# Three edits to the order of a two-layer backbone kernel: weight splits ahead of the norm windows, decay work behind the z projection, and a norm spread in two matmuls

## The chip, the cores and the metric

The kernel runs on one core of a Trainium2 chip. The metric is the device time of one execution in microseconds (us); the time of a version is the median of its runs.

## The reference

Two layers of a hybrid backbone are run over 128 context tokens and 512 latent tokens (640 in all) with a width of 1024. Each layer has three sub-layers, so six in all (s = 0 to 5), and every sub-layer has the same frame:

```python
hf = rmsnorm(x, norm_pre) * (1 + scale) + shift      # scale, shift, gate: SiLU(cond) @ w_mod + b_mod
f  = F(hf)                                           # SwiGLU (s = 0, 2, 3, 5), attention (1), Mamba-2 SSD (4)
x  = x + c * gate * rmsnorm(f, norm_post)            # c = 0.5 for SwiGLU, 1 for the mixers
```

SwiGLU is `(silu(h @ w_gate) * (h @ w_up)) @ w_down` with 2816 hidden columns. The SSD mixer projects to z, x, B, C and dt, takes `dt = softplus(dt_raw + dt_bias)`, forms decays `exp(cumsum(dt * a))` in chunks of 128 tokens, scans forward and backward, multiplies by `silu(z)` and normalises. All is fp32.

## The kernel before

Activations lie transposed: 128 features on the partitions, tokens along the free axis, in KD = 8 blocks. The 640 tokens are two halves of C = 320 (h = 0 and 1).

**Units.** Every projection is cut into units: one output block of 128 features, for one half or for both. A unit runs through nk blocks of the contraction (8, or 11 in the down projections `dnA` and `dnB`). Each block takes three fp32r matmuls of 320 columns per half, because activations and weights are each split into a high and a low part (`xh`, `xl`; `wh`, `wl`): line 1577. A half unit has 24 or 33 matmuls, a full one 48 or 66. Each engine walks the same list `units` in its own program; inside an engine the order is that of the program, and semaphores join them.

**Weights.** SyncE loads the raw tile of a unit into one of two buffers `raw`, once the tile two units earlier has been split. ScalarE's `high` (line 696) rounds it into `wh`, VectorE's `low` (line 1017) writes raw - high into `wl`. There are SPLITS = 3 slots for the split tiles. At the top of iteration u ScalarE runs `high(units[u + 2])`, which waits until `unit_done` has counted unit u - 1. VectorE runs `low(units[u + 2])` in iteration u; where it stands there is what the first edit changes.

**Norm windows.** Where a sub-layer ends and the next begins, the units are half units: the last projection runs L0 (half 0, eight units), then L1 (half 1), and the first projection of the next sub-layer runs F0 (half 0, ten units), then F1 (half 1). `window0` puts the post-norm, the update of x and the next pre-norm of half 0 under the units of L1; `window1` puts those of half 1 under the units of F0. A norm goes like this: ScalarE squares the blocks, GpSimd adds some of them, TensorE sums over the partitions with matmuls against ones (`total`, line 1499), ScalarE takes the root (`root`, line 729), VectorE takes the reciprocal and multiplies it into the identity, giving `dg` (`spread`, lines 1028 to 1031), TensorE multiplies ones by `dg` so that the factor stands in PSUM on all partitions (`spread`, line 1518), and VectorE scales with it (`update`, lines 1041 to 1048; `normed`, line 1054). ScalarE then writes `xh` (line 735) and VectorE `xl` (`lows`, line 1062). The first unit of F0 or F1 waits block by block for its `xl`.

Where TensorE takes each step is written out by unit and tenth of a unit, and VectorE's steps by unit:

```python
POST_SPREAD = {0: (1, 0), 1: (1, 2)}
PRE_SPREAD = {0: (4, 4), 1: (6, 5)}
PRE_SCALE = {0: 4, 1: 6}
NORMED = {0: {4: (0,), 5: (1,), 6: (2,), 7: (3,)}, 1: {6: (0,), 7: (1,), 8: (2,), 9: (3,)}}
```

So the pre-norm factor of half 0 is spread in unit 4 of L1 and that of half 1 in unit 6 of F0. The last pair of `lows` of half 1 comes in the iteration of F1's first unit. In `F0` of the SwiGLU sub-layers VectorE also forms the hidden activations after every odd unit (`ht`, `hh`, `hl`, lines 1435 to 1439), from the SiLU that ScalarE takes after every even one (line 964). In sub-layer 4 the first projection is z (`sz`, ten blocks in F0 and F1, then the other six as full units, `szB`, with the dt projection `sdt` between them); ScalarE takes its SiLU (line 989), scales it (line 991) and issues its spill to memory (line 994).

**Decays.** Under `szB` the decay tables of the scan are made, by steps that bear the unit's number m. In m = 0 ScalarE takes an exponential and a logarithm for the softplus (lines 855, 857), VectorE does the rest and ends with `tick` (line 1215), and TensorE transposes the result at the start of unit 2 (line 1698). In m = 3 TensorE sums da at the unit's start, ScalarE takes the exponentials `wdt` and `cd` (lines 867, 868), and TensorE writes to the same banks at the start of unit 4 (line 1709). In m = 4 ScalarE takes `ec` (line 871), for the start of unit 5 (line 1723). In m = 5 ScalarE copies the rows (line 876), VectorE forms `rk_rows` and `lk` (lines 1247 to 1253), and TensorE needs that in the middle of the first unit of `sx`, the next projection (line 1723 again).

Of the kernel before, what the change touches and what calls it, by code (L numbers as in the profile page):

```python
# [8 lines left out]
ALU = mybir.AluOpType  # L9
# [7 lines left out]
C = T // 2  # L17
# [157 lines left out]
def build(nc, d, subs):  # L175
    phases = [p for s in subs for p in phases_of(s)]
    units = units_of(phases)
# [18 lines left out]
    with ctx:  # L196
        def sb(name, shape, dt=F32):
            return ctx.enter_context(nc.sbuf_tensor(name, shape, dt))
# [9 lines left out]
        wh = sb("wh", [128, SPLITS, KMAX * 128], F32R)  # L208
        wl = sb("wl", [128, SPLITS, KMAX * 128], F32R)
        nbuf = sb("nbuf", [128, 6 * C])  # L210
        dg = sb("dg", [128, 2, C])
        mod = sb("mod", [128, 2 * MT, 2])
        bmod = sb("bmod", [128, 2 * MT, 2])
        npre = sb("npre", [128, 6, KD, 2])
# [3 lines left out]
        ones = sb("ones", [128, 128])  # L218
# [208 lines left out]
        def bc_last(ap, n):  # L427

            return ap.rearrange("p (a o) -> p a o", o=1).to_broadcast([ap.shape[0], ap.shape[1], n])

        def bc_mid(ap, n):

            return ap.rearrange("p (o b) -> p o b", o=1).to_broadcast([ap.shape[0], n, ap.shape[1]])
# [254 lines left out]
        def _(act):  # L688
# [161 lines left out]
            def decays(m):  # L850

                A = nc.scalar.activation
                if m == 0:
                    act.wait_ge(sp_dve, 1)
                    A(ex[0:64, :], neg[0:64, :], ACT.Exp).then_inc(sp_act, 1)
                    act.wait_ge(sp_dve, 2)
                    A(sp_ln[0:64, :], up[0:64, :], ACT.Ln).then_inc(sp_act, 1)
                    act.wait_ge(ssd_in, 64)
                    A(arow, arow, ACT.Exp).then_inc(sp_act, 1)
                    nc.scalar.copy(identr, ident)  # L860
                    nc.scalar.copy(tmaskr, tmask)
                if m == 2:
                    act.wait_ge(dt_floor, 1)
                    A(lndt[:, :, :], lndt[:, :, :], ACT.Ln).then_inc(ln_done, 1)
                if m == 3:
                    act.wait_ge(dec_sum, 1)
                    A(wdt[:, :, :, :], P[:, 6, 0:320].rearrange("p (w j h) -> p w j h", w=2, j=BLK), ACT.Exp).then_inc(dec_exp, 1)
                    A(cd[:, :, :], P[:, 7, 0:320].rearrange("p (j h) -> p j h", j=BLK), ACT.Exp).then_inc(dec_exp, 1)
                if m == 4:
                    act.wait_ge(dec_sum, 2)  # L870
                    A(ec[:, :, :, :], P[:, 6, 0:320].rearrange("p (w j h) -> p w j h", w=2, j=BLK), ACT.Exp).then_inc(dec_exp, 1)
                if m in (5, 6):
                    act.wait_ge(rows_sum, m - 4)
                    if m == 6:
                        act.wait_ge(rows_done, 1)
                    nc.scalar.copy(hi_rows.bitcast(F32R), flat(3)[:, 0:T]).then_inc(rows_hi, 1)
# [62 lines left out]
            for u in units:  # L939
                p, s = u.p, u.p.s  # L940
                if u.u + 2 < len(units):
                    high(units[u.u + 2])
                where, i = u.place
                if p.name == "ain" and not where:
                    prepare(i - AHEAD)
                if where == "L0" and i:
                    post_square(s, 0, units[p.u0 + i - 1], i - 1)
                    post_factor(s, i - 1)
                if where == "L1":
                    window0(s, i, (p.name, s))  # L950
                if where == "F0" and s:
                    last = phases_of(s - 1)[-1].name
                    window1(s, i, (last, s - 1))
                if s == 2 and p.name == "guA" and u.u == p.u0 + 2 * AHEAD:

                    act.wait_ge(sc_in, 64)
                    for c in range(2):
                        nc.scalar.activation(sc[c][:, :], sc[c][:, :], ACT.Silu).then_inc(silu_c, 1)
                if p.name in ("guA", "guB") and u.n % 2 == 0:

                    if u.event >= 2:
                        act.wait_ge(hh_done, u.event - 1)
                    act.wait_ge(unit_done, u.u + 1)
                    nc.scalar.activation(tokens(sg[:, u.event % 2, :], u), acc(u), ACT.Silu).then_inc(sg_done, 1)  # L964
                elif p.name == "sx":
                    q, n = u.u - p.u0, u.n
                    b = q % 2
                    act.wait_ge(unit_done, u.u + 1)
                    act.wait_ge(conv_done, q + 1)
                    nc.scalar.copy(pad[:, b, 2:2 + CTX], acc(u)[:, 0, 0:CTX])  # L970
                    nc.scalar.copy(pad[:, b, CTX + 6:C + 6], acc(u)[:, 0, CTX:C])
                    nc.scalar.copy(pad[:, b, C + 6:T + 6], acc(u)[:, 1, :]).then_inc(pad_done, 1)
                    if n == 20:

                        for i in range(4):
                            act.wait_ge(z_out[i], 16 * len(z_units[i::4]))
                    act.wait_ge(conv_done, q + 3)
                    nc.scalar.activation(xs[:, n, 0:CTX], cv[:, b, 0:CTX], ACT.Silu)
                    nc.scalar.activation(xs[:, n, CTX:T], cv[:, b, CTX + 4:T + 4], ACT.Silu).then_inc(xs_done, 1)
                elif p.name in ("sz", "szB"):  # L980
                    if p.name == "szB":
                        decays(u.n)
                    i, n = z_units.index(u), p.w0 + u.n
                    if i >= 4:
                        act.wait_ge(z_out[i % 4], 16 * (i // 4))
                    act.wait_ge(ssd_in, 64)
                    act.wait_ge(unit_done, u.u + 1)
                    z = tokens(zb[:, i % 4, :], u)
                    nc.scalar.activation(z, acc(u), ACT.Silu).then_inc(freed["act"], len(u.hs))
                    act.wait_ge(freed["act"], u.freed)  # L990
                    nc.scalar.activation(z, z, ACT.Copy, scale=gvec[:, n:n + 1]).then_inc(z_scaled, 1)
                    act.wait_ge(z_scaled, i + 1)
                    c0, c1 = C * u.hs[0], C * u.hs[-1] + C
                    act.dma_start(d["zspill"][n][:, c0:c1], zb[:, i % 4, c0:c1]).then_inc(z_out[i % 4], 16)
                if p.name == "sx" and u.u == p.u0:
                    decays(6)
                if p.name == "ain" and u.u == p.u1 - 1:
                    attention(p)
                if p.name == "sx" and u.u == p.u1 - 1:
                    scan()  # L1000
# [5 lines left out]
        def _(dve):  # L1006
# [13 lines left out]
            def spread(kind, s, h):  # L1020

                if kind == POST and s == 4:

                    dve.wait_ge(tot_done[h], norm_no(kind, s) + 1)
                    dve.wait_ge(g_eps, 1)
                    V.scalar_tensor_tensor(r3[:, h, 1, :], norm_total(kind, s, h), 1.0 / D, ey[:, h, :], ALU.mult, ALU.add).then_inc(g_var[h], 1)
                dve.wait_ge(rt_done[h], norm_no(kind, s) + 1)
                me(V.reciprocal(r3[:, h, 1, :], r3[:, h, 0, :]))
                me.wait()
                V.tensor_tensor(dg[:, h, 0:256].rearrange("p (b c) -> p b c", b=2), bc_mid(ident, 2), bc_last(r3[:, h, 1, 0:2], 128), ALU.mult)  # L1030
                V.tensor_scalar(dg[:, h, 256:C], ident[:, 64:128], r3[:, h, 1, 2:3], None, ALU.mult).then_inc(dg_done[h], 1)

            def update(s, h, pair):

# [343 lines left out]
            def pre_factor(s):  # L1378

                m0 = SHIFT[s]  # L1380
                with_bias(m0, 2 * KD)
                V.scalar_tensor_tensor(ga[:, :, :], mod[:, m0 + KD:m0 + 2 * KD, :], 1.0, npre[:, s, :, :],
                                       ALU.add, ALU.mult).then_inc(fac_ready, 1)
# [18 lines left out]
            for u in units:  # L1402
                p, s, n = u.p, u.p.s, u.n
                where, i = u.place
                if where == "L0" and i == 0:
                    post_factor(s)
                    if s < last_sub:
                        pre_factor(s + 1)
                if where == "L1":
                    window0(s, i)  # L1410
                if where == "F0" and s:
                    window1(s, i)
                if where == "F1" and i == 0 and s:
                    lows(s, 1, KD - 2)
                    lows(s, 1, KD - 1)
                if u.u + 2 < len(units):
                    low(units[u.u + 2])
                if p.name == "ain" and not where:
                    prepare(i - AHEAD)
                if p.name == "sx" and u.u == p.u0:  # L1420
# [72 lines left out]
        def _(pe):  # L1493
# [21 lines left out]
            def spread(kind, s, h):  # L1515
                scale = norm_scale(kind, s, h)
                pe.wait_ge(dg_done[h], norm_no(kind, s) + 1)
                nc.tensor.matmul(scale, ones[:, :], dg[:, h, :], start=True, stop=True).then_inc(rb_ready[h], 1)

            def window0(s, place):  # L1520

# [460 lines left out]
```

## Time and profile before

| | |
|---|---|
| three runs | 3044.41, 3049.11, 3050.82 us (median 3049.11) |
| the profiled execution, its own time | 3044.41 us |
| its span, first to last instruction | 3042.6 us |
| mean granted TensorE clock | 0.986 of full speed |
| TensorE, VectorE, ScalarE, GpSimd busy | 94%, 59%, 34%, 9% |

The profile gives, for one execution, every instruction's start and duration on its engine (PE is TensorE, DVE VectorE, ACT ScalarE, POOL GpSimd) and, where an engine stood idle, which instruction released it. Times in a timeline are us from the start of the span.

### The profile page before, as it was taken

How to read it: one execution, taken by the hardware profiler on the slowest of the kernel's cores; microseconds unless marked ns; L12 is line 12 of the kernel's file. 1: busy time of each engine (PE TensorE's matmuls, PEld its weight loads, DVE VectorE, ACT ScalarE, POOL GpSimd, SP SyncE). 2: the span in 40 equal slices, each digit the busy share in tenths (PEclk: the TensorE clock that was granted, in tenths of full speed). 3: DMA queues.
4: the chain of work that ended last, by engine and by line, in shares of the span. 5: the costliest groups of instructions: out<-in, count | busy, mean ns of one | idle time of the engine just before them, and what ended most of it. 6: DMA issues, size and time to landing. Idle time of an engine off the chain costs nothing.

```text
span 3042.6 us, 47607 instructions
## 1 busy us (share of the span) xinstructions
PE 2857.1 (94%) x19634; PEld 2735.5 (90%) x19634; DVE 1803.7 (59%) x2715; ACT 1042.5 (34%) x1684; POOL 282.9 (9%) x233
## 2 busy tenths in 40 slices
PE   2999999997789999999999999999878899999998
PEld 1999999986579999999999999999845599999997
DVE  7566665755657555657665646457777737532334
ACT  2411114444765211135211125653323425311123
POOL 1000002100010000011000002000037611000002
PEclk9999999999999999999999999999999999999999
DMA  5444544421033543443453434622211133322233
GB/s 192 143 153 169 163 154 141 135 90 44 22 98 120 162 149 125 152 149 115 155 160 123 152 111 129 178 82 70 90 45 29 39 105 110 121 88 65 77 101 114
DMA packets 105176, 351.40 MB, mean 115 GB/s; under 512 B 11008, under 2 KB 27648, under 8 KB 104576
## 3 DMA queue, kind: packets, MB, share of 16 engines
q1 hardware_dynamic: 99328, 339.30, 34.8%
q10 hardware_dynamic: 5632, 9.05, 0.9%
q8 instruction: 156, 2.56, 0.4%
q14 instruction: 60, 0.49, 0.1%
HBM read 337.69 MB, written 10.62 MB: 114 GB/s over the span
## 4 chain that ended last, share of the span: by engine, by line
PE 79%; DVE 10%; ACT 4%; issue 3%; POOL 2%; DMA 1%; DVEq 0%; ACTq 0%; SPq 0%; POOLq 0%
PE P L1577 72%; DVE cv L1467 3%; ACT pb L807 1%; DVE st L1147 1%; PE P L1499 1%; DVE wl L1017 1%; POOL nbuf L604 1%; PE P L1816 1%; DMA mraw<-wmod_d 1%; ACT wh L696 1%; PE P L1745 1%; PE P L1781 1%; PE P L1601 1%; POOL mraw L623 1%; DVE xl L1062 1%
## 5 line engine op out<-in xcount | busy, mean ns | idle before, releaser
L1577 PE MATMUL P<-xh,wh 128*128 128x320 f32 x4016 | 1017.9, 313 | 6.3 <-DVE xl L1359 4.2
L1577 PE MATMUL P<-xl,wh 128*128 128x320 f32 x4016 | 1006.4, 310 | 0.0
L1577 PE MATMUL P<-xh,wl 128*128 128x320 f32 x4016 | 1006.2, 310 | 0.0
L696 ACT CAST wh<-raw 128x1024 fp32r<-128x1024 f32 (+1 forms) x431 | 483.2, 1121 | 1022.6 <-PE P L1577 851.6
L1017 DVE TENSOR_TENSOR wl<-raw,wh 128x1024 fp32r<-128x1024 f32 (+1 forms) x431 | 567.3, 1316 | 322.8 <-ACT wh L696 322.4
L1577 PEld LDWEIGHTS P<-xh,wh 128*128 128x128 f32 x4016 | 696.8, 189 | 15.7 <-issue 11.8
L1577 PEld LDWEIGHTS P<-xl,wh 128*128 128x128 f32 x4016 | 696.6, 189 | 1.1 <-issue 0.2
L1577 PEld LDWEIGHTS P<-xh,wl 128*128 128x128 f32 x4016 | 696.8, 188 | 0.0
L1577 PE MATMUL P<-hh,wh 128*128 128x320 f32 x1408 | 381.5, 312 | 0.0
L1577 PE MATMUL P<-hl,wh 128*128 128x320 f32 x1408 | 378.6, 309 | 0.0
L1577 PE MATMUL P<-hh,wl 128*128 128x320 f32 x1408 | 378.6, 310 | 0.0
L604 POOL TENSOR_TENSOR nbuf<-nbuf 128x320 f32<-128x320 f32 x108 | 148.5, 1378 | 2363.1 <-ACT nbuf L711 2363.1
L1577 PEld LDWEIGHTS P<-hh,wh 128*128 128x128 f32 x1408 | 250.6, 188 | 0.6
L1577 PEld LDWEIGHTS P<-hl,wh 128*128 128x128 f32 x1408 | 250.5, 188 | 0.6
L1577 PEld LDWEIGHTS P<-hh,wl 128*128 128x128 f32 x1408 | 250.5, 188 | 0.0
L1435 DVE TENSOR_TENSOR ht<-P,sg 128x640 f32<-128x640 f32 (+1 forms) x108 | 75.7, 700 | 270.3 <-issue 166.6
L964 ACT ACTIVATE sg<-P 128x640 f32<-128x640 f32 (+1 forms) x108 | 65.6, 608 | 461.8 <-PE P L1577 461.7
L1107 DVE SCALAR_TENSOR_TENSOR nbuf<-mraw,sc 128x1024 f32<-128x1024 f32 x128 | 156.4, 1222 | 74.2 <-PE P L1577 73.1
L1107 DVE SCALAR_TENSOR_TENSOR mraw<-mraw,sc 128x1024 f32<-128x1024 f32 x144 | 177.2, 1231 | 0.0
L1453 DVE COPY ft<-P 128x640 f32<-128x640 f32 (+1 forms) x56 | 40.8, 728 | 202.6 <-PE P L1577 202.6
L1499 PEld LDWEIGHTS P<-ones,nbuf 128*128 128x128 f32 x504 | 71.0, 214 | 35.1 <-DMA x<-x_d 16.4
L1499 PE MATMUL P<-ones,nbuf 128*128 128x1 f32 x504 | 70.6, 261 | 31.2 <-ACT nbuf L711 25.0
(228 smaller groups left out, 2390.2 us busy)
## 6 DMA issues: line engine op xcount, KB each, us to landing
raw<-wgu_d SPq DMA_DIRECT2D x216, 512.0 KB, 3.6
mraw<-wmod_d SPq DMA_DIRECT2D x144, 512.0 KB, 3.5
raw<-wdB_d SPq DMA_DIRECT2D x64, 704.0 KB, 4.1
raw<-wdA_d SPq DMA_DIRECT2D x32, 704.0 KB, 5.3
raw<-ain_d SPq DMA_DIRECT2D x28, 512.0 KB, 3.5
raw<-sz_d SPq DMA_DIRECT2D x26, 512.0 KB, 3.8
raw<-sx_d SPq DMA_DIRECT2D x24, 512.0 KB, 3.5
raw<-aout_d SPq DMA_DIRECT2D x16, 512.0 KB, 3.5
```

The source lines that it names most:

```text
L604: G.tensor_tensor(sq_slot(h, 0), sq_slot(h, 0), sq_slot(h, k), ALU.add).then_inc(ssq_add[h], 1)
L623: G.tensor_tensor(m, m, eb, ALU.add).then_inc(em_add, 1)
L696: nc.scalar.copy(wh[:, u.u % SPLITS, 0:n], raw[:, u.u % 2, 0:n]).then_inc(hi_done, 1)
L807: nc.scalar.activation(pb[:, i % 2, h, 0:job.n], score(job)[:, h, :], ACT.Exp, bias=st[:, 1, q, h:h + 1], scale=1.0 if job.kind[0] == "n" ...
L964: nc.scalar.activation(tokens(sg[:, u.event % 2, :], u), acc(u), ACT.Silu).then_inc(sg_done, 1)
L1017: V.tensor_tensor(wl[:, u.u % SPLITS, 0:n], raw[:, u.u % 2, 0:n], wh[:, u.u % SPLITS, 0:n].bitcast(F32), ALU.subtract).then_inc(lo_done, 1)
L1107: V.scalar_tensor_tensor(products if c == 0 else w, w, 1.0, sc[c][:, :], ALU.mult, ALU.mult, accum_out=mod[:, t, c:c + 1]).then_inc(mod_ma ...
L1435: V.tensor_tensor(t, acc(u), tokens(sg[:, e % 2, :], u), ALU.mult).then_inc(freed["dve"], 2 * len(u.hs))
L1453: V.tensor_copy(tokens(ft[:, n, :], u), acc(u)).then_inc(freed["dve"], len(u.hs))
L1467: ins = V.scalar_tensor_tensor(cv[:, b, :], src, w[:, k:k + 1], cv[:, b, :], ALU.mult, ALU.add)
L1499: ins = nc.tensor.matmul(norm_total(kind, s, h)[:, b:b + 1], sq_slot(h, k)[:, c0:c0 + 128], ones[:, 0:1], start=start and b == 0, stop=sto ...
L1577: ins = nc.tensor.matmul(P[:, u.banks[i], 0:C], w[:, u.u % SPLITS, k * 128:(k + 1) * 128], m[:, k, C * h:C * h + C], start=(k == 0 and w i ...
```

## The change

1. In VectorE's loop over the units, `low(units[u.u + 2])` moves from behind `window0`, `window1` and the first `lows` of F1 to ahead of them.
2. In ScalarE's loop, the `decays` step of a `szB` unit moves from ahead of the SiLU, the scaling and the spill of z to behind them.
3. `dg` has three blocks of 128 columns, written by one VectorE operation, of which the third is read from column 64 on. TensorE spreads it with two matmuls of 256 and 64 columns, where one of 320 stood.

```diff
-        dg = sb("dg", [128, 2, C])
+        dg = sb("dg", [128, 2, 3, 128])
...
                 elif p.name in ("sz", "szB"):
-                    if p.name == "szB":
-                        decays(u.n)
                     i, n = z_units.index(u), p.w0 + u.n
...
                     act.dma_start(d["zspill"][n][:, c0:c1], zb[:, i % 4, c0:c1]).then_inc(z_out[i % 4], 16)
+                if p.name == "szB":
+                    decays(u.n)
...
-                V.tensor_tensor(dg[:, h, 0:256].rearrange("p (b c) -> p b c", b=2), bc_mid(ident, 2), bc_last(r3[:, h, 1, 0:2], 128), ALU.mult)
-                V.tensor_scalar(dg[:, h, 256:C], ident[:, 64:128], r3[:, h, 1, 2:3], None, ALU.mult).then_inc(dg_done[h], 1)
+                V.tensor_tensor(dg[:, h, :, :], bc_mid(ident, 3), bc_last(r3[:, h, 1, :], 128), ALU.mult).then_inc(dg_done[h], 1)
...
+                if u.u + 2 < len(units):
+                    low(units[u.u + 2])
                 if where == "L1":
                     window0(s, i)
...
                     lows(s, 1, KD - 1)
-                if u.u + 2 < len(units):
-                    low(units[u.u + 2])
...
-                nc.tensor.matmul(scale, ones[:, :], dg[:, h, :], start=True, stop=True).then_inc(rb_ready[h], 1)
+                nc.tensor.matmul(scale[:, 0:256], ones[:, :], dg[:, h, 0:2, :].rearrange("p b c -> p (b c)"), start=True, stop=True)
+                nc.tensor.matmul(scale[:, 256:C], ones[:, :], dg[:, h, 2, 64:128], start=True, stop=True).then_inc(rb_ready[h], 1)
```

## Rows read from the trace of the kernel before

**Rows 1.** The page, busy us (share of the span) and instructions per engine.
```profile
PE 2857.1 (94%) x19634; PEld 2735.5 (90%) x19634; DVE 1803.7 (59%) x2715; ACT 1042.5 (34%) x1684; POOL 282.9 (9%) x233
```

**Rows 2.** List of waits: who waited for whom, us in total, times, longest.
```profile
ACT wh L696 <- PE P L1577: 851.6, 216, 8.6
...
DVE wl L1017 <- ACT wh L696: 322.4, 174, 6.4
...
PE P L1577 <- DVE wl L1017: 1.1, 1, 1.1
```

**Rows 3.** Timeline, L1 of sub-layer 2: start, us, engine, line, operands [idle before, releaser].
```profile
1388.01 1.50 PE L1499 MATMUL P<-ones,nbuf 128*128 128x1 f32 x12 [1.02 <-POOL nbuf L604]
...
1390.58 1.38 ACT L696 CAST wh<-raw 128x1408 fp32r<-128x1408 f32 x1 [0.77 <-PE P L1577]
...
1391.48 0.25 DVE L1031 TENSOR_SCALAR dg<-cst,r 128x64 f32<-128x64 f32 x1
...
1392.09 0.70 PE L1518 MATMUL P<-dg,ones 128*128 128x320 f32 x2
...
1394.00 1.62 DVE L1017 TENSOR_TENSOR wl<-raw,wh 128x1408 fp32r<-128x1408 f32 x1
```

**Rows 4.** Timeline, F0 units 6 to 9 of sub-layer 3.
```profile
1436.81 1.04 ACT L696 CAST wh<-raw 128x1024 fp32r<-128x1024 f32 x1
...
1438.31 0.70 PE L1518 MATMUL P<-dg,ones 128*128 128x320 f32 x2
...
1439.05 1.00 DVE L1054 SCALAR_TENSOR_TENSOR ft<-x,ga,P 128x320 f32<-128x320 f32 x2 [1.30 <-PE P L1518]
...
1442.14 0.44 ACT L964 ACTIVATE sg<-P 128x320 f32<-128x320 f32 x1
...
1453.30 1.01 DVE L1062 SCALAR_TENSOR_TENSOR xl<-ft,mod,xh 128x320 fp32r<-128x320 f32 x2
```

**Rows 5.** Timeline, F0 units 6 and 7 of sub-layer 4.
```profile
1916.84 0.70 PE L1518 MATMUL P<-dg,ones 128*128 128x320 f32 x2
...
1918.24 1.06 ACT L696 CAST wh<-raw 128x1024 fp32r<-128x1024 f32 x1 [0.45 <-ACT zb L991]
...
1920.12 0.42 ACT L989 ACTIVATE zb<-P 128x320 f32<-128x320 f32 x1
...
1921.59 1.05 ACT L696 CAST wh<-raw 128x1024 fp32r<-128x1024 f32 x1 [0.45 <-ACT zb L991]
```

**Rows 6.** Timeline, `szB` of sub-layer 4.
```profile
1976.24 0.74 ACT L855 ACTIVATE ex<-neg 64x640 f32<-64x640 f32 x1 [1.71 <-DVE neg L1197]
...
1982.40 0.71 ACT L989 ACTIVATE zb<-P 128x640 f32<-128x640 f32 x1
...
1984.42 1.05 ACT L696 CAST wh<-raw 128x1024 fp32r<-128x1024 f32 x1 [0.45 <-ACT zb L991]
...
1986.07 0.06 DVE L1215 MEMSET tick<- 128x1 f32 x1
...
1986.38 0.49 PE L1698 MATMUL P<-cst,dtr 64*128 64x64 f32 x5 [0.21 <-DVE tick L1215]
...
2000.23 0.43 ACT L868 ACTIVATE cd<-P 128x320 f32<-128x320 f32 x1
...
2015.53 0.88 DVE L1247 TENSOR_SCALAR rk_rows<-P,scst 128x640 f32<-128x640 f32 x1
...
2018.01 0.61 DVE L1253 TENSOR_SCALAR rk_rows<-rk_rows,scst 128x640 f32<-128x640 f32 x1
```

**Rows 7.** Chain that ended last, in order of time, around sub-layer 3: start, us, what.
```profile
1370.82 0.54 PE P L1518 x2
...
1424.14 0.56 PE P L1499 x6
```

**Rows 8.** Two readings at 530 us: the timeline, and engines' busy us, clock, DMA.
```profile
529.41 1.50 PE L1499 MATMUL P<-ones,nbuf 128*128 128x1 f32 x12 [1.02 <-POOL nbuf L604]
...
530.00:535.00 5.00, 5.00 (x27) 5.00 (x27) 1.17 (x4) 2.01 (x3) 0.76 (x1) 0.66 0.00 2
```

## The prediction

> **What bounds the kernel now.** I read the page first, then the chain of waits, the list of waits, the timelines of the stretches that the diff touches, and busy time with granted clock in stretches of 5 us. TensorE is busy 94% of 3042.6 us [rows 1], and on the chain that ended last nearly everything is its matmuls of line 1577. So a new wait of TensorE is paid in full, and work on other engines costs only where TensorE, or the loop of VectorE and ScalarE in `sx`, waits for it.
>
> The split of the weights couples three engines. ScalarE's `high` of iteration u makes `wh` of unit u+2 and cannot begin before unit u-1 has ended (851.6 us of such waits); VectorE's `low` of iteration u waits for that `high` (322.4 us) [rows 2]. So inside a window `low` cannot end earlier than the previous unit's end plus one `high` plus one `low`. Before, the window work stood ahead of that.
>
> **Part 1: `low` ahead of the windows, first half (L1, place 4).** In sub-layer 2, unit L1-3 ends just before 1390.58, where `high` (1.38 us) starts. VectorE takes the reciprocal and ends `dg` at 1391.73, without `high`; TensorE takes it at 1392.09 and did not wait [rows 3]. After the change VectorE must wait for `high` (1391.96) and run `low` (1.62 us in the same rows) before the reciprocal: 1393.6, plus 0.8 for reciprocal and `dg`, is 1394.4. TensorE arrives at 1392.2 and waits 2.2 us. With 8 row blocks the same sum is 1.05 + 1.22 + 0.8 less 1.3 us of matmuls ahead of the wait: 1.8 us. There are five such places (sub-layers 0 to 4): 10 us. Bounds: 6, where TensorE comes late at half clock (below), and 11. I take 10, plus 1 for the chain of squares ahead of it: two updates (1.65 us each) now stand behind a `low` that waits, so the last evacuation and the GpSimd additions that TensorE already waits 1.02 us for [rows 3] come up to 0.4 us later. 11 us.
>
> **Second half (F0, place 6).** `high` runs from 1436.81 to 1437.86, `low` would end at 1439.05 and `dg` at 1439.9. TensorE is there at 1438.35 [rows 4]: 1.5 us.
>
> What is late next is more than the stall. VectorE scales pair 0 at 1440.65 (TensorE's spread to the first scaling took 0.74 us). Pair 1 now stands behind `low` of F0-7, which waits for `high` of F0-7, which ScalarE runs after the SiLU of F0-6, with its table load, at F0-6's end: SiLU ends at 1444.0, `high` at 1445.05, `low` at 1446.2. Before, pair 1 was scaled and pair 0's low parts written while VectorE waited for that `high`. From 1446.2 on come pair 1 with pair 0's lows (1.9), the three `ht` operations (1.3), `low` (1.2), pair 2 (1.9); another ScalarE step (pair 2's `xh`, SiLU, `high`) puts F0-9's `low` at 1453.6 to 1454.8; pair 3 and `ht` end at 1457.9, F1-0's `low` at 1459.1, the last two lows at 1460.05. TensorE's F1-0 needs them for k = 6 and 7. Before, they ended at 1454.3 (1453.30 + 1.0), and TensorE came to k = 7 at 1438.9 + 105 matmuls of 0.147 = 1454.3: there was no slack at all. So this half costs 1460.05 - 1454.3 = 5.7 us, stall at the spread included. Three transitions have this form (into sub-layers 2, 3 and 5): 17 us.
>
> Into sub-layer 1 nothing has a SiLU, and the same count gives 1.5 and 0.9: 2.4 us. Into sub-layer 4 ScalarE scales and spills z between `root` and `high`: `high` starts only at 1918.24, TensorE is at the spread at 1916.84 [rows 5]. `dg` is then ready at 1918.24 + 1.05 + 1.22 + 0.85 = 1921.4, a stall of 4.5. After it every pair costs one turn of `xh` (1.0), z (1.5), `high` (1.05), `low` (1.15) and scaling (0.6), 5.3 us against 3.5 of TensorE: `high` at 1925.3, 1930.6, 1935.9, last lows at 1944.4. F1-0 ends at 1944.85; before it ended about 1933.3: 11.5 us in all. Second halves together 31 us. Bounds: 10.5 (only the stalls at the spread, everything later hidden) and 36 (each turn 0.5 longer).
>
> What it could gain: weight tiles are hardly ever late, TensorE waited 1.1 us for `wl` in the whole span [rows 2]. I count nothing.
>
> **Part 2: ScalarE's `decays` behind z.** The 16-column stage `szB` has six units of 48 matmuls, 7.04 us each. From SiLU to ScalarE's next instruction is 2.02 us (1982.40 to 1984.42), and it starts 0.1 after the unit's end [rows 6].
> - decays(0): exponential ended at 1976.98, `tick` came 9.1 us later (a 4.1 us reciprocal is in between), TensorE asked for it at 1986.17 and waited 0.21 [rows 6]. Now the exponential follows unit 0's end (1979.17): + 0.1 + 2.02 + table load 1.28 + 0.74 = 1983.3; `tick` at 1992.4. New wait 6.2 - 0.2 = 6.0 us.
> - decays(3): two exponentials (0.77) whose result TensorE asks for directly at the unit's end: 0.1 + 2.02 + 1.28 + 0.77 = 4.2 us. Before they had ended at 2000.66, inside unit 3 [rows 6].
> - decays(4): 0.1 + 2.02 + 1.28 + 0.44 = 3.8 us.
> - decays(5): copy 0.68, then 3.1 us on VectorE (2015.53 to 2018.62): ready 6.0 us after the unit's end. TensorE asks 24 matmuls later (3.55): 2.4 us.
> Sum 16.4 us. The `sx` stage behind it is a loop of VectorE and ScalarE that starts with the end of its first unit, so it moves by the same amount. z freed earlier gives nothing: no wait of TensorE for its buffers is among the waits. Bounds 10 (half of the first wait hidden) and 18.
>
> A table load stands here at 1.28 us and the next ACTIVATE follows within 0.02 (2.02 us from 1982.40 holds none; the sums above use 1.28). The Trainium skill, "ScalarE: Activation LUTs", section "What ACT_TABLE_LOAD costs", adds a drain of about 1.38 us to each switch. By that the three new switches on the path would make 16.4 into about 20.5; this trace shows no such drain behind a load, so the sum goes by 1.28.
>
> **Part 3: `dg` in one operation, spread in two matmuls.** VectorE: the 64-column operation (0.25 [rows 3]) goes and the other grows by 128 columns: nothing, and nothing waits on the difference once `low` stands ahead. TensorE: one fp32 matmul is two passes, 0.54 us for 320 columns, 0.27 each; 64 columns would be 0.054 each, but a pass with its own weight load and one column takes 0.56 / 6 = 0.093 [rows 7]. So at least 2 x 0.04 = 0.08, at most 2 x 0.093 = 0.19 more, times 24: 2 to 4.5 us. I take 2.
>
> **The clock.** In 530 to 535 us the granted clock is 0.66: half speed for 3.4 us, right behind the 1.02 us gap at 529.4; the same gap at 1388.01 was followed by none [rows 3, 8]. Each fall costs (1 - 0.66) x 5 = 1.7 us. Nine of the new waits are over 2.3 us (four in `szB`, four at F1-0, the spread into sub-layer 4); I count a fall for each, and for a third of the ten shorter ones: 12 x 1.7 = 20 us. Bounds 0 and 32.
>
> **Sum.** 11 + 31 + 16.4 + 2 + 20 = 80 us. On the profiled execution's 3044.4 us (span 3042.6) that is 3125; it is the fastest of the three runs, 4.7 below the median 3049.1, so I put the median at 3128, about 2.6% slower.
>
> **Rivals.**
> - A: the cascade behind the spread is absorbed; only the stalls at the places of the spread count. 11 + 10.5 + 16.4 + 2 + 12 of clock = 52: about 3101. For it: VectorE is only 59% busy. Against: before, the last lows arrived with no slack.
> - B: TensorE's clock does not fall behind the new waits: 60 us, 3109. For it: the gap at 1388.01 without one.
> - C: faster. Mechanism: `low` first frees `raw` earlier, the next weight load leaves earlier, and the L1 windows, where TensorE now loses 1.02 us three times and about 2 us twice, close up: 7 us at most, 3042. It decides only if `high` of the iteration has already ended when VectorE arrives, so that `low` never waits; the 322.4 us of waits speak against it.
> - D: no change: ScalarE and VectorE run ahead of TensorE everywhere. Rows 3 and 6 speak against it: the `dg` and `tick` were ready 0.4 us before they were used or later.
>
> **Chances.** Forecast (cascade, falls of the clock) 0.60, A 0.15, B 0.17, C 0.04, D 0.04. The measurement tells 0.2% (6 us) from no change. Slower 0.92, same 0.04, faster 0.04. The range takes in A less its smallest bounds and the forecast with all falls: 3088 to 3152.
>
> **What would show it.** TensorE waits for `dg` ten times more, 1 to 2 us each and once 4.5; for `xl` at each F1-0; for `tick`, `cd`, `ec` and `rk_rows` in `szB`, 6, 4, 4 and 2.5 us. 48 matmul passes more of 64 columns, each under 0.1 us. Many short pieces at half clock. The prediction is wrong if `low` in L1-4 and F0-6 ends before TensorE's spread, or if F1-0 runs without a gap.

## The result, and the profile after

The changed kernel takes 3146.01 us (median of 6 runs, 3144.38 to 3148.43). The kernel before takes 3047.61 beside it (3044.41 to 3052.22). The ratio is 1.0322, with a 95% interval of 1.0308 to 1.0335: 98 us, or 3.2%, slower. The forecast was 3128, with a range of 3088 to 3152. One of the four executions of edit 1 alone (below) ran at a granted clock of 0.75 and took 3593.43 us, where the other three took 3108.35 to 3111.45; it is left out of that kernel's ratio.

The page of the changed kernel (span 3142.1 us) has the line that answers to [rows 1]:

```profile
PE 2897.6 (92%) x19682; PEld 2769.1 (88%) x19682; DVE 1799.8 (57%) x2691; ACT 1039.8 (33%) x1684; POOL 302.3 (10%) x233
```

TensorE has 48 matmul passes more, as counted. But it is also busy 40.5 us longer, and 48 short passes cannot take that: the same matmuls ran slower, at a lower clock. The other 59 us of the 99.5 us in span are idle time of TensorE.

The list of waits of the changed kernel shows who caused it. It has the rows that answer to [rows 2], and below it six that the kernel before had not, or had smaller:

```profile
DVE wl L1017 <- ACT wh L696: 405.5, 215, 14.6
...
PE P L1517 <- DVE dg L1030: 58.1, 13, 28.9
...
PE P L1577 <- DVE xl L1061: 19.2, 9, 3.6
...
PE P L1698 <- DVE tick L1214: 6.5, 1, 6.5
...
PE P L1709 <- ACT cd L868: 5.6, 1, 5.6
...
PE P L1723 <- ACT ec L871: 5.2, 1, 5.2
...
PE P L1723 <- DVE rk_rows L1252: 3.8, 1, 3.8
```

The row for `dg` stood in the kernel before as follows:

```profile
PE P L1518 <- DVE dg L1031: 40.6, 3, 28.4
```

So TensorE waits for `dg` ten times more, 17.5 us in all. It waits nine times for `xl` (19.2, and 1.0 more in two short waits at line 1498), where nothing of the kind stood before. The four waits in `szB` are 21.1 us, less the 0.2 that `tick` cost before [rows 6]. Together that is 58.6 us. VectorE's own wait in `low` for ScalarE's `high` has grown by 83 us [rows 2]: this is where `low` now stands and holds back what comes behind it.

**L1.** The timeline of the changed kernel at L1-3 of sub-layer 2, which answers to [rows 3] (start, duration, engine, line, operands, idle before and releaser):

```profile
1409.40 1.37 ACT L696 CAST wh<-raw 128x1408 fp32r<-128x1408 f32 x1 [0.78 <-PE P L1577]
...
1410.88 1.63 DVE L1017 TENSOR_TENSOR wl<-raw,wh 128x1408 fp32r<-128x1408 f32 x1 [1.04 <-ACT wh L696]
...
1411.22 2.00 POOL L604 TENSOR_TENSOR nbuf<-nbuf 128x320 f32<-128x320 f32 x1 [4.45 <-ACT nbuf L711]
...
1412.42 0.17 DVE L1028 RECIPROCAL r<-r 128x3 f32<-128x3 f32 x1
...
1412.62 1.01 DVE L1030 TENSOR_TENSOR dg<-cst,r 128x384 f32<-128x384 f32 x1
...
1413.69 1.22 PE L1517 MATMUL P<-dg,ones 128*128 128x256 f32 x2 [2.62 <-DVE dg L1030]
```

The reader is to see one chain of five steps, one behind the other: the unit ends, `high` runs, `low` runs, then the reciprocal, then `dg`, and only then TensorE goes on. Before, reciprocal and `dg` were through by the time `high` was [rows 3].

**F0 and the first unit of F1.** The same view of the changed kernel in sub-layer 3, which answers to [rows 4]:

```profile
1460.29 1.04 ACT L696 CAST wh<-raw 128x1024 fp32r<-128x1024 f32 x1
...
1461.43 1.23 DVE L1017 TENSOR_TENSOR wl<-raw,wh 128x1024 fp32r<-128x1024 f32 x1 [1.13 <-ACT wh L696]
...
1462.78 0.56 DVE L1030 TENSOR_TENSOR dg<-cst,r 128x384 f32<-128x384 f32 x1
...
1463.39 0.70 PE L1517 MATMUL P<-dg,ones 128*128 128x256 f32 x2 [1.43 <-DVE dg L1030]
...
1468.95 1.23 DVE L1017 TENSOR_TENSOR wl<-raw,wh 128x1024 fp32r<-128x1024 f32 x1 [3.65 <-ACT wh L696]
...
1470.09 1.00 DVE L1053 SCALAR_TENSOR_TENSOR ft<-x,ga,P 128x320 f32<-128x320 f32 x2
...
1480.00 0.42 PE L1577 MATMUL P<-xh,wh 128*128 128x320 f32 x1 [1.61 <-DVE xl L1061]
...
1483.35 0.64 PE L1577 MATMUL P<-xh,wh 128*128 128x320 f32 x1 [2.17 <-DVE xl L1061]
```

The spread is only 1.43 late. The row at 1468.95 is the second half of the damage: VectorE stands 3.65 us before the `low` of F0-7, because ScalarE's `high` stands behind the SiLU of F0-6 and its table load, which wait for the end of TensorE's unit, and pair 1's scaling (1470.09) stands behind it. TensorE then meets the unfinished `xl` at 1480.00 and at 1483.35.

**szB.** The same view of the changed kernel in sub-layer 4, which answers to [rows 6]:

```profile
2045.49 0.76 PE L1698 MATMUL P<-cst,dtr 64*128 64x64 f32 x5 [6.47 <-DVE tick L1214]
...
2064.25 1.28 ACT L987 ACT_TABLE_LOAD   x1 [3.45 <-PE P L1577]
...
2065.55 0.70 ACT L987 ACTIVATE zb<-P 128x640 f32<-128x640 f32 x1
...
2067.50 1.28 ACT L867 ACT_TABLE_LOAD   x1 [0.39 <-ACT zb L989]
2068.79 0.44 ACT L867 ACTIVATE wdt<-P 128x320 f32<-128x320 f32 x1
2069.13 0.43 ACT L868 ACTIVATE cd<-P 128x320 f32<-128x320 f32 x1
...
2069.70 1.41 PE L1709 MATMUL P<-da,mraw 128*128 128x160 f32 x4 [5.55 <-ACT cd L868]
```

There are two table loads between the unit's end and `cd`, not one. The first is SiLU's, for z itself (2064.25). I had missed it, and here it comes only after the unit has ended.

**The clock.** Busy time in stretches of 5 us of the changed kernel; the third number from the right is the granted clock, which answers to [rows 8]:

```profile
1415.00:1420.00 5.00, 5.00 (x30) 5.00 (x30) 1.74 (x5) 2.10 (x5) 0.00 (x0) 0.80 0.06 22
...
1485.00:1490.00 5.00, 5.00 (x25) 5.00 (x24) 1.23 (x1) 1.37 (x2) 0.00 (x0) 0.64 0.25 86
...
2045.00:2050.00 5.00, 4.51 (x19) 4.42 (x20) 4.57 (x8) 0.53 (x1) 0.00 (x0) 0.50 0.61 196
2070.00:2075.00 5.00, 5.00 (x20) 5.00 (x20) 1.38 (x2) 0.49 (x1) 0.00 (x0) 0.50 0.32 106
2085.00:2090.00 5.00, 4.50 (x82) 4.19 (x83) 1.23 (x1) 1.29 (x2) 0.00 (x0) 0.56 0.27 71
```

Behind the first two waits of `szB` TensorE works at 1.2 GHz for a whole stretch (0.50), behind the third nearly so (0.56). 19 or 20 matmuls stand in the first two, where a stretch at full clock holds 36 (shown below with the extra matmuls). To put a number on it, I take for each stretch of 5 us (1 - granted clock) x busy time of TensorE, and add them up over the span: **the half-clock loss**. It is 25.3 us before and 57.2 after, 31.9 more. This compares one execution with one. The mean granted clock was 0.972 to 0.974 in the executions of the changed kernel and 0.980 to 0.987 in those of the kernel before, so the growth is real; its size depends on which execution of before is taken, and the profiled one (0.986) is among those with the least half clock.

### The profile page after: what moved, and what is told of

It is laid out like the page before. It is cut to its first block, busy times and chain, and to the rows that moved or that the text cites. A ratio compares the mean times of both kernels' runs of the same rounds, so it can differ in the third digit from the quotient of the medians.

```text
span 3142.1 us, 47667 instructions
## 1 busy us (share of the span) xinstructions
PE 2897.6 (92%) x19682; PEld 2769.1 (88%) x19682; DVE 1799.8 (57%) x2691; ACT 1039.8 (33%) x1684; POOL 302.3 (10%) x233
## 4 chain that ended last, share of the span: by engine, by line
PE 76%; DVE 12%; ACT 6%; issue 4%; POOL 2%; DMA 1%; ACTq 0%; DVEq 0%; SPq 0%; POOLq 0%
PE P L1577 68%; DVE cv L1466 3%; DVE wl L1017 2%; ACT wh L696 2%; PE P L1498 1%; ACT pb L807 1%; DVE st L1146 1%; PE P L1816 1%; POOL nbuf L604 1%; DMA mraw<-wmod_d 1%; DVE ft L1053 1%; PE P L1781 1%; PE P L1745 1%; PE P L1601 1%; DVE xl L1061 1%
## 5 line engine op out<-in xcount | busy, mean ns | idle before, releaser
L1577 PE MATMUL P<-xh,wh 128*128 128x320 f32 x4016 | 1023.6, 314 | 25.2 <-DVE xl L1061 19.2
L604 POOL TENSOR_TENSOR nbuf<-nbuf 128x320 f32<-128x320 f32 x108 | 167.8, 1558 | 2392.3 <-ACT nbuf L711 2392.3
L1434 DVE TENSOR_TENSOR ht<-P,sg 128x640 f32<-128x640 f32 (+1 forms) x108 | 75.7, 700 | 272.7 <-issue 167.8
```

The source lines that it names most:

```text
L604: G.tensor_tensor(sq_slot(h, 0), sq_slot(h, 0), sq_slot(h, k), ALU.add).then_inc(ssq_add[h], 1)
L1434: V.tensor_tensor(t, acc(u), tokens(sg[:, e % 2, :], u), ALU.mult).then_inc(freed["dve"], 2 * len(u.hs))
L1577: ins = nc.tensor.matmul(P[:, u.banks[i], 0:C], w[:, u.u % SPLITS, k * 128:(k + 1) * 128], m[:, k, C * h:C * h + C], start=(k == 0 and w i ...
```

## The experiments

Each is set against runs of the kernel before on the same chip, and the differences in us are those of the ratio. Those medians of before were 3046.91 (for the three single edits and the factor ahead of `low`), 3049.68 (`low` moved at the first unit of F1 alone and in L1 alone), 3049.62 (in F0, and in F0 with that unit) and 3049.43 (the kernel without SiLU and the three with extra matmuls). The difference of the changed kernel in this measure is 98.

### The three parts by themselves

Edit 1, `low` ahead of the windows:

```diff
                 if where == "L0" and i == 0:
...
+                if u.u + 2 < len(units):
+                    low(units[u.u + 2])
                 if where == "L1":
...
-                if u.u + 2 < len(units):
-                    low(units[u.u + 2])
```

> The kernel before with the first edit alone (low ahead of the windows). Theory: low waits for high, and everything behind it in the window is late: ten waits of TensorE for dg of 1.2 to 3.4 us and waits for xl at each F1-0, about 38 us of waits in the changed kernel, with half clock behind them: 3048 + 60 = 3108 (3098 to 3116). Rival A, only the waits for dg count: + 30. Rival C, earlier loads gain: - 7 to 0.

Measured: ratio 1.0204 (1.0188 to 1.0220), 62 us. The waits for `dg` are 57.9 us in 13, those for `xl` 19.0 in 9, and the half-clock loss is 51.0.

Edit 2, `decays` behind z:

```diff
-                    if p.name == "szB":
-                        decays(u.n)
                     i, n = z_units.index(u), p.w0 + u.n
...
+                if p.name == "szB":
+                    decays(u.n)
```

> The kernel before with the second edit alone (decays behind z). Theory: four waits of TensorE (tick 6.3, cd 5.6, ec 5.2, rk_rows 3.8: 21 us) and about 10 us of half clock behind them: 3048 + 31 = 3079 (3073 to 3084). If the clock cost is only 1.7 us for each of the four waits, + 28; with no clock cost + 21. If the waits were hidden behind the sx loop, 0.

Measured: ratio 1.0111 (1.0097 to 1.0125), 34 us. The waits are those of the whole change: `tick` 6.5, `cd` 5.6, `ec` 5.2, `rk_rows` 3.8. The half-clock loss is 42.2.

Edit 3, `dg` in three blocks and the spread in two matmuls:

> The kernel before with the third edit alone (dg in one operation, spread in two matmuls). Theory: two more weight loads for each of 24 spreads, 0.08 to 0.19 us each: + 2 us (0 to + 5), hardly to be told from nothing. Rival: the split shifts a wait or a fall of the clock, more than 5 us either way.

Measured over 5 rounds: ratio 1.0025 (1.0013 to 1.0036), 7.6 us. I had expected 2 (0 to 5), so this missed, and the rival, a shifted fall of the clock, is what the rows show. The waits for `dg` stay as they were (40.7 in 3). Where nothing else changed, the time from one spread to the next is 0.11 us longer (22.90 for 22.79, 410.08 for 409.97). For 24 spreads that makes 2.6 us. The rest is half clock, as far as one profiled execution tells: its span is 12.9 us longer than that of the kernel before, and its half-clock loss is 36.2, 10.9 more. Timeline and granted clock of this kernel, at the place of [rows 3]:

```profile
1392.09 2.16 PE L1498 MATMUL P<-ones,nbuf 128*128 128x1 f32 x12 [1.01 <-POOL nbuf L604]
...
1395.00:1400.00 5.00, 5.00 (x21) 4.88 (x21) 1.13 (x3) 1.74 (x2) 0.87 (x1) 0.54 0.00 0
```

The gap is the same 1.01 us as before, but here half clock follows it. In the kernel before one did at 529.4 and none at 1388.01 [rows 3, 8].

The three single edits sum to 104 us, the whole change is 98. So they add up, within the intervals. The half-clock losses do not: in the single profiled executions they are 25.7, 16.9 and 10.9 us more than before, 53.5 together, where the whole change has 31.9 more. The waits of TensorE are the firm part of this account; how much half clock an execution has is only known roughly.

### Is the wait for dg the root of the rest? The factor ahead of low

Edit 1, but the reciprocal and `dg` of the pre-norm are done ahead of `low`, and only the rest of the windows behind it.

> First edit alone, but with the pre-norm's reciprocal and dg ahead of low in L1-4 and F0-6; scaling and lows stay behind low. Theory (cascade): the ten waits for dg go, the waits for xl at F1-0 stay, shortened by 1.4 us each into sub-layers 2, 3, 5 and by about 4 into sub-layer 4: about 21 us of waits and 10 of half clock, + 32 over before (25 to 40), some 28 under the first edit alone. Rival (all comes from the wait for dg): within 5 us of before.

Measured: ratio 1.0144 (1.0130 to 1.0158), 44 us. The list of waits of this kernel:

```profile
PE P L1518 <- DVE dg L1031: 40.7, 3, 28.6
...
PE P L1577 <- DVE xl L1062: 19.5, 10, 4.1
```

The waits for `dg` are back where they were before the change. Those for `xl` are all there still. I had said 32 us (25 to 40) and shorter waits for `xl`: that missed, they did not shrink at all. Curing the spread gives back 18 us of 62 and leaves the larger part: VectorE comes late to the first unit of F1 because of `low` itself, not because the spread was late.

### Where along the sub-layer does low cost?

Three kernels take edit 1 apart by place, a fourth joins two of them. Each keeps `low` where it was except where the condition holds:

```diff
+                if u.u + 2 < len(units) and (where == "F1" and i == 0):
+                    low(units[u.u + 2])
                 if where == "L1":
...
-                if u.u + 2 < len(units):
+                if u.u + 2 < len(units) and not (where == "F1" and i == 0):
                     low(units[u.u + 2])
```

> The kernel before, with low moved ahead only at the first unit of F1 (one place in each sub-layer but the first), where lows of the second half's last two blocks come right behind it. The theory of the cascade: what my prediction put at F0's place 6 and the cascade together has its larger part here, since at this place alone VectorE makes TensorE wait for xl: the 9 waits of 19 us in all of the whole first edit stay, none for dg is added, the stages between the second spread and the next are 415 to 417 long in sub-layers 2, 3 and 5 (409.97 before), and the time is 25 to 35 us over that of before with the falls of the clock behind the waits. The rival, that VectorE has to be late from F0's place 6 for it: alone the move costs 0 to 10 us.

> The kernel before, with low moved ahead only in L1 (the statistics of the first half). The theory: 5 new waits for dg of about 2 us each at L1's place 4, which with the falls of the clock behind them cost 12 to 20 us; the second half, F0 and F1 keep their times, so that this and the move at the first unit of F1 leave 10 to 20 of the 62 us of the whole first edit for F0's place 6. The rival, that VectorE carries its lateness on from L1 into F0 and F1: waits for dg and xl in F0 and F1 too, and 25 us or more.

Measured: at the first unit of F1 alone ratio 1.0049 (1.0034 to 1.0064), 15 us; in L1 alone 1.0053 (1.0036 to 1.0070), 16 us. The second is what its theory said, with shorter waits: five more for `dg`, 7.4 us (10 forecast), and from the second spread to the next post-norm's 409.96 us, as before. The first lies between both of its theories. The list of waits of that kernel:

```profile
PE P L1520 <- DVE dg L1031: 40.4, 3, 28.3
PE P L1579 <- DVE xl L1062: 9.2, 5, 3.6
```

Only half of the waits for `xl` come from this place by itself. So I went on to F0, with the condition `where == "F0"`, and then with both.

> The kernel before, with low moved ahead only in F0 (the statistics of the second half). The move in L1 alone and the move at the first unit of F1 alone cost 15 to 16 us each, 31 of the 62 of the whole edit. Theory: F0 alone makes TensorE wait for dg five more times, 10 us in all (one of 3.4 or more in sub-layer 4), and with the falls of the clock behind them it costs 13 to 20 us, with at most 2 us of new waits for xl; the rest of the 62 us is an interaction (next kernel). The rival, that F0 holds the whole rest by itself: waits for xl in F1 as well, and 28 to 34 us.

> The kernel before, with low moved ahead in F0 and at the first unit of F1. Theory: with VectorE late from F0's place 6 each first unit of F1 costs its whole price, where alone it did so in sub-layer 2 only: 9 waits for xl of 19 us in all (5 of 9.2 us in the move at F1's first unit alone), the stages behind the second spread take 415.5 to 417 in sub-layers 2, 3 and 5, and the time is 42 to 50 us over that of before, 10 or more above the sum of the two single moves. The rival, plain addition: 5 waits for xl and the sum of the two single kernels.

Measured: F0 alone ratio 1.0124 (1.0108 to 1.0140), 38 us; F0 and the first unit of F1 1.0149 (1.0127 to 1.0170), 45 us. In F0 alone my theory (13 to 20 us) was wrong. The rival is nearer: the waits for `xl` in F1 are there, and the cost is above even its 28 to 34 us. Its list of waits:

```profile
PE P L1520 <- DVE dg L1031: 50.8, 8, 28.5
PE P L1579 <- DVE xl L1062: 11.6, 7, 3.6
```

They are there with `low` of F1-0 left in its old place. With both moved:

```profile
PE P L1579 <- DVE xl L1062: 18.9, 9, 3.2
```

That is the number of the whole change, where the two single moves have 11.6 in 7 and 9.2 in 5, 20.8 in 12. So the waits overlap a little. VectorE that comes late from F0 and VectorE that does one `low` too early in F1 would delay the same last low parts; this is argued, not shown. In time 38 and 15 are 53, and both together are 45 (39 to 52); with the intervals of the single moves (33 to 43, and 10 to 20) that leaves open whether anything but these waits overlaps. The 10 us or more above the sum, which I had expected of the last kernel, are not there. L1 is separate: 45 and 16 are 61, and the whole edit is 62.

### What makes the waits in szB longer than summed? No SiLU

```diff
-                    nc.scalar.activation(z, acc(u), ACT.Silu).then_inc(freed["act"], len(u.hs))
+                    nc.scalar.activation(z, acc(u), ACT.Copy if p.name == "szB" else ACT.Silu).then_inc(freed["act"], len(u.hs))
```

> The changed kernel, with z of the six szB units only copied out of PSUM by ScalarE instead of passed through SiLU, so these z blocks are left out of the computation of the reference. The theory of the switch: in the changed kernel the waits for cd, ec and the ranked rows are 1.3 to 1.4 us longer than I had summed, because ScalarE loads SiLU's table (1.28) after TensorE has released the unit and then Exp's table again, both behind TensorE's last matmul; without SiLU only the copy is left. Then cd's wait is about 4.3 (from 5.6), ec's about 2.6 to 3.9 (from 5.2), the one for the ranked rows about 2.5 (from 3.8), the wait for tick stays at 6.5, and the time is 4 to 6 us under the changed kernel's, 3140 to 3142. The rival, that a drain around each switch or the exponentials themselves are the longer part: the waits keep their length to 0.3 us, and the time stays at 3145 to 3147.

Measured: median 3134.49, ratio 1.0281 (1.0266 to 1.0297), 12 us under the changed kernel. The list of waits of this kernel:

```profile
PE P L1698 <- DVE tick L1214: 6.5, 1, 6.5
...
PE P L1709 <- ACT cd L868: 4.3, 1, 4.3
...
PE P L1723 <- ACT ec L871: 2.7, 1, 2.7
...
PE P L1723 <- DVE rk_rows L1252: 2.5, 1, 2.5
```

`cd` and `rk_rows` lose 1.3 us each, which is one table load. `ec` loses 2.5: both loads go, for Exp's table stays in place from one unit to the next. `tick` keeps its 6.5, since SiLU's table was already there when its unit ended. The waits are as forecast, 5.1 us less. The time is 12 less (1.0281 against 1.0322, each within 0.0015), and I had said 4 to 6. Of the stretch from the second spread into sub-layer 4 to the end of `szB` (154.67 us in the changed kernel, 145.59 here) 9.1 us are gone: 5.1 of waits and some 4 of half clock, because behind the shorter wait for `ec` no fall follows. The other 3 us lie in the scan stage, where the half clock stands at other places in each profiled execution; they are not explained by this edit.

The time that a switch of tables takes shows in the same rows. The Trainium skill, "ScalarE: Activation LUTs", section "What ACT_TABLE_LOAD costs", adds a drain of about 1.38 us to each switch of tables. Here the load takes 1.28 us and the ACTIVATE of the changed kernel stands 0.02 behind it (2064.25 to 2065.55), and taking the load away gives back 1.3. The measurement decides: no drain. That the sum with the drain, 20.5 us in the prediction, lies so near the measured 20.9 is chance: what was missing in the sum was a second load of 1.28 in three places.

### Does the idle time lower the clock? Extra matmuls in szB

In the changed kernel, extra matmuls on TensorE ahead of the four waits, into a bank that is free and is overwritten later:

```diff
+                            fill = {("szB", 2, 0): 40, ("szB", 4, 0): 34, ("szB", 5, 0): 32, ("sx", XT, 5): 22}.get((p.name, u.n, tenth), 0)
...
+                                for _ in range(fill):
+                                    nc.tensor.matmul(P[:, bank, 0:C], wh[:, u.u % SPLITS, 0:128], rh[:, 0, 0:C], start=True, stop=True)
```

> The changed kernel, with 22 to 40 extra matmuls of 320 columns (their result is overwritten) ahead of each of TensorE's four long waits of the szB stretch, so that TensorE works while it would wait. The theory that the idle time lowers the clock, and that the work behind it then runs at half speed: the stretch from szB's first weights to its end, 88 us in the changed kernel, loses the 10 us of half clock and keeps its 21 us of waits, so the stretch is 77 to 80 us and the time 3134 to 3138. The rival, that the clock there falls for a reason other than the idle time: the low clock behind the waits stays and the time is 3145 or more, more still if the extra matmuls outlast the waits.

Measured: median 3138.31, ratio 1.0295 (1.0281 to 1.0309), 8 us under the changed kernel (1.0308 to 1.0335). Timeline and granted clock of this kernel at the first of the waits:

```profile
2042.30 6.03 PE L1573 MATMUL P<-xh,wh 128*128 128x320 f32 x40
2048.73 0.52 PE L1707 MATMUL P<-cst,dtr 64*128 64x64 f32 x5 [0.41 <-DVE tick L1214]
...
2045.00:2050.00 5.00, 4.59 (x33) 4.26 (x32) 4.80 (x8) 3.48 (x4) 0.00 (x0) 1.00 0.17 66
2050.00:2055.00 5.00, 5.00 (x36) 5.00 (x35) 3.28 (x5) 0.00 (x0) 0.00 (x0) 1.00 0.70 208
```

TensorE starts the work behind the wait at the same distance from the unit's end, 6.4 us, but at full clock: 36 matmuls in a stretch where the changed kernel had 19. From F1's end to the end of `szB` the stretch falls from 88 to 78 us. So the 10.7 us of half-clock loss in this stretch go with the idle time: TensorE's waiting is what sets it off, and it makes up most of the 13 us that edit 2 costs beyond its 20.9 us of waits.

### The same in the kernel before, and the third edit with it

The kernel before, with 4 to 7 extra matmuls in the gaps of L1 where TensorE waits for GpSimd's and ScalarE's squares:

```diff
+                        fill = {(3, 6): 7, (3, 9): 4}.get(place, 0) if s % 3 == 1 else {(3, 9): 6}.get(place, 0)
...
+                        for _ in range(fill):
+                            nc.tensor.matmul(P[:, 6, 0:C], wh[:, place_slot[0], 0:128], (hh if s % 3 != 1 else xh if s == 1 else yh)[:, 0, 0:C], start=True, stop=True)
```

> The kernel before, with 4 to 7 extra matmuls of 320 columns (their result is overwritten) in TensorE's 1.0 us gaps inside the third low part of L1, in each sub-layer. The theory that such a gap brings a fall of the clock that costs 1.2 to 2.6 us: of the falls that the profile of before has behind these gaps two or three go, the mean clock rises from 0.986, and the time is 2 to 7 us under that of before (3041 to 3045). The rival, that the falls come from the total of work in L1 and the gap is only where they show: they stay, or move a few us on, and the time is within 1 us of before or over it.

> The kernel before with the change's third edit alone (dg in three blocks, the spread in two matmuls) and with the same extra matmuls in the 1.0 us gaps of L1. The third edit alone had cost 8 to 10 us where 2.5 us lie in the instructions of the 22 spreads. Theory: the rest is falls of the clock behind L1's gaps, which this edit only sets off; with the gaps filled what stays is the instructions, and the time is 2 to 4 us over that of the kernel with the extra matmuls alone. The rival, that the shape or placement of dg costs the time elsewhere: the difference to that kernel stays at 7 to 10 us.

Measured over 5 rounds: 3042.16 us for the first (ratio 0.9975, 0.9966 to 0.9984), 7 us faster than the kernel before, and 3046.53 for the second (0.9989, 0.9980 to 0.9998). The first is the fastest kernel here. Its timeline and granted clock at the place of [rows 8]:

```profile
528.76 1.04 PE L1534 MATMUL P<-hh,wh 128*128 128x320 f32 x6
...
530.00:535.00 5.00, 5.00 (x35) 4.84 (x36) 1.39 (x5) 2.00 (x3) 0.66 (x1) 1.00 0.06 23
```

Six matmuls that compute nothing fill 1.04 us, and the stretch behind them holds 35 instructions at full clock, where it held 27 at 0.66 [rows 8]. The half-clock loss falls from 25.3 to 17.0, 8.3 us, which covers the gain of 7. It is not one lucky execution: the mean granted clock is 0.986 to 0.989 in the 11 of this kernel, and 0.980 to 0.986 in the 21 of the kernel before that ran with them. The third edit on top of that costs 4.4 us instead of the 7.6 that it costs alone; I had said 2 to 4. Of these 2.6 are its own instructions. With intervals of 3 to 4 us on each figure, 4.4 and 7.6 cannot be told apart, so it is not shown that a part of the cost sat behind L1's gaps. A part did not: the profiled execution of the second kernel has a half-clock loss of 26.1, at places without a gap of L1 (at 2530 us and around 715 us, for example). Why those falls move with so small an edit stays open.

## Why the prediction was right, and where its terms were off

The forecast was slower by 80 us on the profiled execution; its span grew by 99.5. The mechanism stands: `low` and what is behind it wait for `high`, and TensorE for both. Of the five terms the clock and `szB` were sized too small and L1 too large, so that a part of the misses cancels.

- **L1, 11 us forecast.** The five waits are 1.52, 1.25, 2.62, 1.21 and 1.37: 8.0 us. The longest, 2.62, is the only one with no half clock in the unit ahead of it; ahead of the others it is there (0.50 in the stretches from 920, 1900 and 2620, 0.79 in that from 530), so TensorE comes late and waits less. The bound of 6 allowed for this. The 1 us for the squares ahead did not come: the waits for GpSimd's additions are 6.3 where they were 6.2. The chain is the one described, with one thing not counted, which makes the longest 2.6 for 2.2: `dg` takes 1.01 there, not 0.56, beside a GpSimd addition.
- **F0 and the first unit of F1, 31 us.** Into sub-layers 2, 3 and 5 the waits are 1.4 + 1.6 + 2.2 = 5.2 us (5.7 forecast); into sub-layer 1 1.4 + 1.1 = 2.6 (2.4); into sub-layer 4 3.4 + 3.6 + 3.1 = 10.2 (11.5). With two of 0.5 that I had not seen, 29.4. The experiments confirm the cascade: it survives when the spread is cured. Rival A, that it is absorbed, is refuted.
- **szB, 16.4 us.** Measured 20.9. This is a mis-sized term. `tick` came near the forecast of 6.0 (6.5, of which 0.2 stood before), but `cd`, `ec` and `rk_rows` are 1.4 us longer each. I had counted 0.1 us from the unit's end to SiLU's start and 2.02 from there on [rows 6], and left out the table load between the two. With the exponential behind z, SiLU's table is replaced each time, and its load waits for the unit's end as SiLU does. It takes 1.28, three times; the exponential's own load, which I had counted, comes on top. Taking SiLU out gave these 1.3 us back. The lower bound of 10 is no sum either: half of the first wait hidden leaves 13.
- **The spread, 2 us.** 0.11 us for each of 24, 2.6 us: right, between its bounds. Alone, the edit costs 7.6, by falls of the clock that I had not put to it.
- **The clock, 20 us.** Measured 31.9, at the upper bound of 32. This is the other mis-sized term. I took 1.7 us for a fall from one stretch of the kernel before. The nine places that I named all have half clock: the four in `szB` cost 10.7 us, 2.7 each, the four at the first units of F1 (stretches from 990, 1480, 1980 and 2690) 7.4, 1.9 each, and the stretches around the spread into sub-layer 4 (1950 to 1965) 3.3. That is 21.4 where 9 x 1.7 is 15.3. So the count held and the price was too low, above all in `szB`. The other 10.5 us are mostly at and ahead of L1's places (1.4 from 1410, 3.2 from 1895), in the attention and in the scan; why the clock falls there more than before is open. Rival B, no falls, is refuted by the extra matmuls.
- **Sum.** 8.0 + 29.4 + 20.9 + 2.6 + 31.9 = 92.8 of 99.5 us. Of the other 7, 6 lie in TensorE's busy time, and they are not assigned. On the last step, 3049.1 + 80 is 3129, not 3128, which changes nothing.
- **Rivals C and D.** `low` waited for `high` in 215 of its 431 turns where it had waited in 174. In the other half C's condition held, and still nothing was gained: the gaps of L1 that C was to close are there as before (6.3 us for 6.2 behind GpSimd), and TensorE's wait for `wl` went from 1.1 to 0.8. D is refuted by each of the three edits alone.

The cascade came out near the forecast because the question asked at each place was what stands behind the moved instruction on its queue. Where `szB` and the clock were off, a price had been taken over from a place where the state was another: a SiLU counted from its own start, a fall of the clock behind a shorter gap.

## What to carry to other kernels

An instruction that waits for another engine is paid by all that stands behind it in its queue: move it only if its input is there on arrival, and follow the lateness on until something takes it up, in sub-layer 3 until 17 to 20 us later at the first unit of F1. When an activation moves, count the table loads of its neighbours too, and whether each can still go ahead of the wait. Where TensorE idles for a microsecond or more, a few matmuls that compute nothing can be worth more than they cost, since the work behind them keeps full clock.

## What the runs showed of the hardware

- Half clock follows a gap of 1.0 us in some executions and places and not in others (0.66 at 529.4, none at 1388.01, 0.54 there with the third edit alone). In the two kernels whose gaps are filled with matmuls, no half clock begins behind a filled one.
- `dg` of 384 columns takes 0.56 us in 19 of its 24 turns and 1.01 in the five in L1, where a GpSimd addition runs beside it. This addition takes 2.00 us there (the row at 1411.22), and 0.87 in the kernel before at the same step. All 108 additions grew from 148.5 to 167.8 us. It is not a slowdown of both at once: in the order in which they start, `low` (1410.88) keeps its 1.63, the addition (1411.22) takes 1.13 longer, and `dg` (1412.62) 0.45 longer. In these rows the one that starts later is the one that takes longer.
- Where a table load stands to the wait of the activation that needs it differs from place to place. For SiLU of z ScalarE stood idle for 3.45 us and only then loaded (1.28 at 2064.25). For the root of a norm it loads ahead of the wait:

```profile
1457.49 1.28 ACT L729 ACT_TABLE_LOAD   x1
...
1460.13 0.27 ACT L729 ACTIVATE r<-P,eps 128x3 f32<-128x3 f32 x1 [1.36 <-PE P L1498]
```

For the root the load costs nothing, and at 2064.25 it costs its full 1.28. What decides between the two is not shown.
